# Rows gathered two tiles ahead of the transposes, with one more VectorE row, and one modulation unit accumulated in another stage

## The diff under test

In the combine stage the products of tiles t and t+1 now stand ahead of the turn of tile t-1, the last tile has two rows in TensorE's products and two written by VectorE, and the scaled x is written by VectorE instead of GpSimd. In layer 0, unit 5 of `w_mod` (the feed-forward gate) is accumulated in the up-projection rather than in the first projection; each unit there has six weight pieces instead of seven, and the first projection's two units begin after its second weight piece.

```diff
-    N, R, PK, HALF = NT * TOPK, (NT - 1) * TOPK, TOPK - 1, KD // 2
+    N, R, HALF = NT * TOPK, (NT - 1) * TOPK, KD // 2
+    PK = (TOPK - 1,) * (NT - 1) + (TOPK - 2,)
+    before = [sum(PK[:t]) for t in range(NT)]
...
             ahead.split(pool, g.ring, begin, 0, s["ah"])
-            pool.wait_ge(s["yg"], NT)
-            for t in range(NT):
-                pool.wait_ge(s["rs1"], t + 1)
-                nc.gpsimd.tensor_scalar(g.x[:, t, :], y[:, t, :], rs[:, 0, t:t + 1], None, ALU.mult).then_inc(s["x1"], 1)
...
             for t in range(NT):
                 bias(t)
-                for k in range(PK):
+                for k in range(PK[t]):
...
                 last.then_inc(s["acc"], 1)
-                if t:
-                    turn(t - 1)
+                if t >= 2:
+                    turn(t - 2)
+            turn(NT - 2)
             turn(NT - 1)
...
             for t in range(NT):
-                n = t * TOPK + PK
                 dve.wait_ge(s["acc"], t + 1)
-                dve.wait_ge(s["y"][n % R], 16 * (n // R + 1))
-                nc.vector.scalar_tensor_tensor(out=y[:, t, :], in0=yg[:, n % R, :], scalar=r.wk[:, t, PK:TOPK], in1=sums(t).rearrange("p h n -> p (h n)"),
-                                               op0=ALU.mult, op1=ALU.add).then_inc(s["row"], 1)
+                for k in range(PK[t], TOPK):
+                    n = t * TOPK + k
+                    dve.wait_ge(s["y"][n % R], 16 * (n // R + 1))
+                    if k > PK[t]:
+                        dve.wait_ge(s["row"], t + k - PK[t])
+                    held = y[:, t, :] if k > PK[t] else sums(t).rearrange("p h n -> p (h n)")
+                    nc.vector.scalar_tensor_tensor(out=y[:, t, :], in0=yg[:, n % R, :], scalar=r.wk[:, t, k:k + 1], in1=held,
+                                                   op0=ALU.mult, op1=ALU.add).then_inc(s["row"], 1)
...
             lows(NT - 2)
+            for t in range(NT):
+                nc.vector.tensor_scalar(g.x[:, t, :], y[:, t, :], rs[:, 0, t:t + 1], None, ALU.mult)
             dve.wait_ge(s["tr"], NT)
...
 def one_by_one(p):
-    u, at = divmod(p, 7)
-    return min(6 * KD, KD * u + min(KD, 2 * at + 2))
+    u, at = divmod(p, 6)
+    return min(7 * KD, KD * u + min(KD, 2 * at + 2))
...
-    rest = ModUnits(nc, g, [(g.mods[1], u) for u in (3, 4, 5)]) if l == 0 else None
+    rest = ModUnits(nc, g, [(g.mods[1], u) for u in (3, 4)]) if l == 0 else None
-    st.pj = Stream(linear_pieces([wi[c] for c in PJ_ORDER], KD), rest, evenly(3 * KD, 13))
+    st.pj = Stream(linear_pieces([wi[c] for c in PJ_ORDER], KD), rest, lambda p: min(2 * KD, -(-2 * KD * p // 13)))
-    st.fu = Stream(ffn_up_pieces(I["w_gu_2"][l]), ModUnits(nc, g, [(following, u) for u in range(6)]) if following else None, one_by_one)
+    st.fu = Stream(ffn_up_pieces(I["w_gu_2"][l]), ModUnits(nc, g, [(g.mods[1], 5)] + [(following, u) for u in range(6)]) if following else None, one_by_one)
```

More of the change, by code:

```diff
@@ L2653, in combine_stage @@
 def combine_stage(nc, g, I, r, ybuf, gate, gain, shift, dst, begin, ahead):
-    N, R, PK, HALF = NT * TOPK, (NT - 1) * TOPK, TOPK - 1, KD // 2
+    N, R, HALF = NT * TOPK, (NT - 1) * TOPK, KD // 2
+    PK = (TOPK - 1,) * (NT - 1) + (TOPK - 2,)
+    before = [sum(PK[:t]) for t in range(NT)]
     HI2, LO2 = slice(NE, 2 * NE), slice(2 * NE, 3 * NE)
     with Stage(nc, "cb", ["ldb", "ldg", "wp", "wf", "w3", "wt", "wfh", "wfl", "bh", "bl", "dg", "acc", "row", "m", "v", "yg", "sq1", "rt1", "rs1", "sq2", "q2", "rt2", "rs2",
-                          "rr", "xn", "tr", "fa", "fd", "hi", "lo", "x1", "ah"], pool_dma=[("y", R)]) as st:
+                          "rr", "xn", "tr", "fa", "fd", "hi", "lo", "ah"], pool_dma=[("y", R)]) as st:
         s = st.s
@@ L2669, in combine_stage @@
         wft = st.sb("wft", [3 * NE, SEQ], F32R)
-        dg = st.sb("dg", [P, NT, PK, P])
+        dg = st.sb("dg", [P, sum(PK), P])
         y = st.sb("y", [P, NT, D])
@@ L2703, in _ @@
                     pool.wait_ge(s["acc"], 1)
-                if n == R + PK:
+                if n == R + PK[0]:
                     pool.wait_ge(s["row"], 1)
@@ L2732, in _ @@
                 bias(t)
-                for k in range(PK):
+                for k in range(PK[t]):
                     n = t * TOPK + k
-                    pe.wait_ge(s["dg"], t * PK + k + 1)
+                    pe.wait_ge(s["dg"], before[t] + k + 1)
                     pe.wait_ge(s["y"][n % R], 16 * (n // R + 1))
                     for h in range(2):
-                        last = nc.tensor.matmul(sums(t)[:, h, :], dg[:, t, k, :], yg[:, n % R, h * BANK:(h + 1) * BANK], start=False, stop=k == PK - 1)
+                        last = nc.tensor.matmul(sums(t)[:, h, :], dg[:, before[t] + k, :], yg[:, n % R, h * BANK:(h + 1) * BANK], start=False, stop=k == PK[t] - 1)
                 last.then_inc(s["acc"], 1)
-                if t:
-                    turn(t - 1)
+                if t >= 2:
+                    turn(t - 2)
+            turn(NT - 2)
             turn(NT - 1)
@@ L2790, in diagonals @@
             def diagonals(t):
-                for k in range(PK):
-                    nc.vector.tensor_scalar(dg[:, t, k, :], g.ident[:, :], r.wk[:, t, k:k + 1], None, ALU.mult).then_inc(s["dg"], 1)
+                for k in range(PK[t]):
+                    nc.vector.tensor_scalar(dg[:, before[t] + k, :], g.ident[:, :], r.wk[:, t, k:k + 1], None, ALU.mult).then_inc(s["dg"], 1)
             def first_root(t):
@@ L2824, in _ @@
             for t in range(NT):
-                n = t * TOPK + PK
                 dve.wait_ge(s["acc"], t + 1)
-                dve.wait_ge(s["y"][n % R], 16 * (n // R + 1))
-                nc.vector.scalar_tensor_tensor(out=y[:, t, :], in0=yg[:, n % R, :], scalar=r.wk[:, t, PK:TOPK], in1=sums(t).rearrange("p h n -> p (h n)"),
-                                               op0=ALU.mult, op1=ALU.add).then_inc(s["row"], 1)
+                for k in range(PK[t], TOPK):
[6 more added lines that the diff above has]
+                                                   op0=ALU.mult, op1=ALU.add).then_inc(s["row"], 1)
                 if t:
                     first_root(t - 1)
-                dve.wait_ge(s["row"], t + 1)
+                dve.wait_ge(s["row"], t + TOPK - PK[t])
                 nc.vector.tensor_tensor(y[:, t, :], y[:, t, :], gate[:, 1, :], ALU.mult).then_inc(s["m"], 1)
```

## What the kernel has to compute

```python
# end of the first block: four expert rows per token, then the final norm
out = jnp.zeros((N + 1, D), jnp.float32).at[slot_tok].add(yb * slot_w[:, None])
x = x + gate * out[:N]
x = rmsnorm(x, final_norm_g)
# second block, each of two layers
cond = jax.nn.silu(c)
for l in range(DEPTH_2):
    mod = cond @ w_mod[l] + b_mod[l]                       # six units of 1024
    sh_a, sc_a, gt_a, sh_f, sc_f, gt_f = split_cols(mod, (D,) * 6)
    h = rms_norm(x, g_attn[l]) * (1 + sc_a) + sh_a
    proj = h @ w_in[l]                                     # first projection
    x = x + gt_a * (attention(proj) @ w_o[l])
    h = rms_norm(x, g_ffn[l]) * (1 + sc_f) + sh_f
    gate, up = split_cols(h @ w_gu[l], (FFN_HIDDEN, FFN_HIDDEN))
    x = x + gt_f * ((silu(gate) * up) @ w_down[l])
```

## Where the time went without the edit

| what | value |
|---|---|
| time, median of 3 runs | 3612.95 us (3605.78 to 3613.14) |
| time of the profiled execution | 3608.57 us |
| its span | 3606.8 us |
| granted TensorE clock, mean | 0.963 |
| busy: TensorE / VectorE / ScalarE / GpSimd | 92% / 73% / 54% / 18% |
| combine stage, to its last work | ends near 2220.1 us |
| first projection of layer 0 | begins at 2222.3 us |
| granted clock, 2168 to 2226 us / 2226 to 2325 us / 2530 to 2756 us | 0.76 / 0.97 / 0.98 |
| VectorE busy, 2226 to 2325 us / 2530 to 2756 us (part of the feed-forward's up-projection) | 81.31 us / 161.55 us |

### Profiler output for the unedited kernel

One profiled execution on the slowest core, in us unless ns is written; L12 is line 12 of the kernel. 1 busy time (PEld: TensorE's weight loads), 2 busy tenths in 40 slices (PEclk: granted clock), 3 DMA queues, 4 the chain that ended last, 5 costly groups with the idle time before them and its releaser, 6 DMA issues. The chain is left out here.

```text
span 3606.8 us, 46280 instructions
## 1 busy us (share of the span) xinstructions
PE 3322.5 (92%) x16672; PEld 2762.1 (77%) x16672; DVE 2630.5 (73%) x3178; ACT 1957.2 (54%) x2693; POOL 636.1 (18%) x611
## 2 busy tenths in 40 slices
PE   6969989997899999999999986989999988989999
PEld 4869987875688888888888864777787877868877
DVE  6868776955799999999999976776775247753323
ACT  6535443321788888888888864375322234742222
POOL 1036740000001010010101013183000014710000
PEclk8989999998899999999999998999999999999999
DMA  5354124732999999999999965411664321123321
GB/s 194 109 209 178 48 104 179 251 112 107 348 388 374 390 371 388 372 388 372 391 372 388 374 260 207 148 36 47 192 198 148 104 85 34 36 71 99 99 94 65
DMA packets 290859, 751.17 MB, mean 208 GB/s; under 512 B 35735, under 2 KB 161367, under 8 KB 237705
## 3 DMA queue, kind: packets, MB, share of 16 engines
q1 hardware_dynamic: 277336, 694.68, 52.9%
q0 software_dynamic: 8480, 36.71, 2.9%
q10 hardware_dynamic: 4896, 17.83, 1.2%
HBM read 697.65 MB, written 57.01 MB: 209 GB/s over the span
## 5 line engine op out<-in xcount | busy, mean ns | idle before, releaser
L2585 DVE TENSOR_TENSOR ex_WP_lo<-ex_W,ex_WP_hi 128x2048 fp32r<-128x2048 f32 x408 | 918.8, 2286 | 42.7 <-ACT ex_WP_hi L2509 38.3
L2509 ACT CAST ex_WP_hi<-ex_W 128x2048 fp32r<-128x2048 f32 x408 | 766.0, 1910 | 196.5 <-PE PS L75 171.7
L73 PE MATMUL PS<-ex_WP_hi,ex_xT_hi 128*128 128x512 f32 x1056 | 418.4, 396 | 11.6 <-DVE ex_xT_lo L2594 6.2
L75 PE MATMUL PS<-ex_WP_hi,ex_xT_lo 128*128 128x512 f32 x1056 | 412.6, 391 | 0.0
L74 PE MATMUL PS<-ex_WP_lo,ex_xT_hi 128*128 128x512 f32 x1056 | 412.2, 390 | 0.0
L2427 POOL COPY r_idc<-r_idx 128x1 uint32 x33 | 75.2, 2278 | 1041.4 <-PE PS L2440 1041.4
L73 PEld LDWEIGHTS PS<-ex_WP_hi,ex_xT_hi 128*128 128x128 f32 x1056 | 198.8, 188 | 64.6 <-issue 25.3
L73 PE MATMUL PS<-ex_WP_hi,ex_aT_hi 128*128 128x512 f32 x576 | 228.9, 397 | 10.1 <-DVE ex_aT_lo L2594 5.3
L75 PEld LDWEIGHTS PS<-ex_WP_hi,ex_xT_lo 128*128 128x128 f32 x1056 | 198.6, 188 | 41.9
L74 PEld LDWEIGHTS PS<-ex_WP_lo,ex_xT_hi 128*128 128x128 f32 x1056 | 199.0, 188 | 39.4
L75 PE MATMUL PS<-ex_WP_hi,ex_aT_lo 128*128 128x512 f32 x576 | 225.9, 392 | 0.0
(11 more groups left out here) (657 smaller groups left out, 8077.8 us busy)
## 6 DMA issues: line engine op xcount, KB each, us to landing
ex_W<-in_w_gate SPq DMA_DIRECT2D x136, 1024.0 KB, 7.3
ex_W<-in_w_up SPq DMA_DIRECT2D x136, 1024.0 KB, 7.6
ex_W<-in_w_down SPq DMA_DIRECT2D x136, 1024.0 KB, 8.0
ringb<-in_w_gu SPq DMA_DIRECT2D x88, 512.0 KB, 4.1
ringb<-in_w_mod SPq DMA_DIRECT2D x72, 512.0 KB, 4.6
ringa<-in_w_mod SPq DMA_DIRECT2D x56, 512.0 KB, 4.9
s_ybuf<-x_sb SPq DMA_DIRECT2D x3, 8192.0 KB, 26.0
ringb<-in_w_down SPq DMA_DIRECT2D x44, 512.0 KB, 3.3
```

The lines of the kernel that those rows point to most:

```text
L73: nc.tensor.matmul(out, lhs.hi, rhs.hi, start=start, stop=False)
L75: return nc.tensor.matmul(out, lhs.lo, rhs.hi, start=False, stop=stop)
L2509: nc.scalar.copy(WP.hi[:, c % RP], W[:, c % RAW]).then_inc(s["hi"], 1)
L2585: nc.vector.tensor_tensor(WP.lo[:, c % RP], W[:, c % RAW], WP.hi[:, c % RP].bitcast(F32), ALU.subtract).then_inc(s["lo"][c % RP], 1)
```

## Forecast, written ahead of the run

Idle TensorE in the combine stage and first projection was taken to lie on the path setting the end. 6 + 7.5 - 1.5 = 12 us saved, from 3612.95 us and profiled 3608.57 us, gave about 3599 us, range 3589 to 3608.

## On the chip

Faster: a run takes 0.58% less time than it did.

The changed kernel takes 3588.41 us (median of 4 runs, 3587.03 to 3589.47) against 3613.05 us before in the same session (3605.78 to 3614.72, 4 runs). The ratio is 0.9942, 95% interval 0.9928 to 0.9955: faster by 21 us, between 16 and 26 (the plain medians lie 24.6 us apart, inside that interval). The two profiled executions span 3585.9 and 3606.8 us, 20.9 us apart, and it is this difference that the traces can explain.

A forecast was written before the change was run, and what follows sets the result against it.

The forecast's parts named there:

- The combine stage, predicted 6 us: Combine stage: TensorE's products two tiles ahead and GpSimd's multiplications moved to VectorE were to save about 6 us.
- ScalarE become the limit: Combine stage: ScalarE, with about 8 us a tile, becomes the limit; last turn at 2206 us, against 2214.26 us before.
- GpSimd's four multiplications go: End of combine stage: GpSimd's 12.21 us, up to 2220.1 us, go; VectorE does them in some 3 us, giving that back.
- The first projection, predicted 7.5 us: First projection, layer 0: fewer accumulations ahead of VectorE's PSUM copy were to save about 7.5 us.
- The wait that I read: First projection: TensorE waited 7.6 us at once for a PSUM bank, copied late behind twelve accumulations.
- The rest of the stage is TensorE's own work and stays: First projection: beyond the 7.6 us bank wait, the remaining time was claimed to be TensorE's work and unchanged.
- five accumulations fewer ahead of the copy: First projection: seven instead of twelve; five at 1.9 us or more take away some 10 us, over the whole wait.
- The up-projection, predicted 1 to 2 us lost: Up-projection: eight more accumulations on VectorE and six pieces a unit were charged 1 to 2 us.
- a unit's first accumulation would wait a piece for the reduction of the unit before: Up-projection: VectorE's first accumulation of a unit may wait a piece for the reduction; within the 1 to 2 us charge.
- it costs the same in either stage: First projection and up-projection: the reduction of unit 5 was claimed to cost the same in either; no size given.
- VectorE's new work: Up-projection: eight accumulations were to add 15 us to VectorE, which had room, being 161.55 us busy of 226.
- my strongest case for a slower kernel: Up-projection: single accumulator blocks VectorE in seven units, splits 3 us late each, 21 us lost, 3621 us; slower given 0.06.

## Looking back

### Why the prediction was right in its direction and short in its size

The main cause of the measured 21 us is TensorE freed of two kinds of wait, each made by the place of work in an engine's order. In the combine stage the products of later tiles no longer stand behind a turn (transpose) that waits for ScalarE (11.4 us of the profiles); in the first projection the copies that free PSUM banks stand behind fewer accumulations of VectorE (11.7 us); the up-projection gives 2.8 us back. With the combine part alone the kernel took 0.9967 of its time before, with the moved unit alone 0.9976, together 0.9942.

I predicted 3599 us. The measured median of 3588.4 us lies 0.6 us under the lower end of my range, 3589 us, while the measured ratio applied to the former 3612.95 us gives 3592 us. The forecast sum was 12 us; the profiles show 20.9.

**The combine stage, predicted 6 us, measured 11.4 us.** The mechanism was right: with TensorE's order alone put back, the stage took 67.8 us instead of 56.6; with the order alone and the other two edits of the stage undone it took 55.5 us. With the old order the stage went round a loop. TensorE's products of a tile stood behind the turn of the tile two before it; VectorE's row of that tile waited for these products; VectorE computes the scale of a tile only behind the next tile's row; and ScalarE waited for that scale before it could write the scaled row that the next turn needs. So scaled rows came 12.8 and 12.9 us apart, and 7.4 us for the last one; with the new order they come 6.5, 9.8 and 7.4 us apart. The waits of VectorE and ScalarE in one such round of the kernel before:

```profile
2189.41 1.28 DVE L2828 SCALAR_TENSOR_TENSOR cb_y<-cb_yg,r_wk,PS 128x1024 f32<-128x1024 f32 x1 [7.21 <-PE PS L2738]
...
2191.11 0.29 ACT L2773 ACTIVATE cb_rt<-cb_q,eps 128x1 f32<-128x1 f32 x1 [6.23 <-DVE cb_q L2799]
```

The stretch from ScalarE's first scaled row to its last, in the windows view, before and after (the fourth engine is ScalarE), and ScalarE's two waits in it in the changed kernel:

```profile
2179.84:2213.04 33.20, 18.72 (x52) 10.59 (x52) 16.80 (x26) 21.48 (x50) 8.51 (x4) 0.78 0.25 99
```

```profile
2177.45:2201.18 23.73, 9.60 (x38) 5.70 (x36) 19.91 (x27) 21.51 (x50) 5.03 (x2) 0.71 0.40 158
```

```profile
2188.01 1.06 ACT L2768 ACTIVATE cb_xn<-cb_y 128x1024 f32<-128x1024 f32 x1 [0.50 <-DVE cb_y L2842]
...
2192.18 0.29 ACT L2772 ACTIVATE cb_rt<-cb_q,eps 128x1 f32<-128x1 f32 x1 [1.62 <-DVE cb_q L2798]
```

The size failed in two terms.
- I let ScalarE become the limit, with about 8 us of work a tile, and put the last turn at 2206 us. The limit was the right one: ScalarE was busy 21.51 of the 23.73 us, 7.2 us a tile, where it had been busy 21.48 of 33.20 us. The last turn came at 2202.40 us, 3.6 us sooner than I said. Of these, 0.5 us are the earlier start of the stage, 1.9 us lie ahead of the first scaled row (23.8 us after the stage's start instead of 25.6), and 1.2 us are ScalarE's three tiles, 23.7 us where my estimate leaves 25.0. The 1.9 us are not a gain of the new order: three kernels with the old order had their first row as early and a stage of 68.0 to 68.1 us. No kernel with the new order had it late, so what that would cost is open.

  The other 2.1 us between the two scaled rows are ScalarE's waits for VectorE. The last tile's products had all begun by 2184 us, but its row began at 2189.10 us, and the second row that the change gives VectorE there took 1.38 us more; in the kernel that keeps only the new order ScalarE's second wait was 0.24 us and the stage 55.5 us. Another reason is a VectorE product of two tensors in SBUF that took 3.28 us, against 1.23 us elsewhere, while GpSimd's split of the first weight piece took 3.30 us against 2.34 us. By the Trainium skill, SBUF — State Buffer, section "SBUF: two separate sides", VectorE and GpSimd share one pair of ports that is held as an exclusive lock for a whole instruction, also by a VectorE operation with two SBUF inputs against a GpSimd operation that reads SBUF; the trace agrees, with both of them stretched only where they meet. GpSimd's split ended at 2186.89 us, and VectorE's product, begun at 2184.69 us, ended 1.08 us behind it.
- I let GpSimd's four multiplications go and VectorE give some 3 us back for them. The two came out even: from the start of the last turn to the end of the stage it was 7.9 us in both kernels. VectorE did the four in 2.73 us, just behind the last turn, and its last work ended 7.1 us after that turn's start instead of 5.5 us; GpSimd's last multiplication, which had ended 5.9 us after it, was gone. In the five kernels where GpSimd multiplies, the next stage begins 2.1 to 2.2 us behind its end; in the three where it does not, 0.7 to 0.8 us behind VectorE's. Why the two gaps differ no run shows.

**The first projection, predicted 7.5 us, measured 11.7 us.** The wait that I read, 7.6 us for a PSUM bank, went, for the reason that I gave: the copy came 25.8 us after the stage's start instead of 35.7. By the Trainium skill, Perfetto Trace Analysis, section "Matmuls", groups of products should rotate through PSUM banks so that the copying of one overlaps the products of the next; here six banks rotated and TensorE still waited, because in VectorE's order the copy stood behind other work. The step that failed was the next one, "The rest of the stage is TensorE's own work and stays": it put at nothing what the table shows below its first line. From the starts of the products:

| TensorE's time beyond its steady pace, us | before | after |
|---|---|---|
| first wait for a bank | 7.8 | 0 |
| half clock after that wait (ten intervals in 4.4 us instead of 2.3) | 2.1 | 0 |
| two waits for the first weight splits | 1.5 | 0 |
| reduction of the unit that moved | 1.7 | 0 |
| second wait for a bank | 0.5 | 2.4 |
| half clock at the stage's beginning, beyond before's | 0 | 0.6 |

That makes 10.6 of the 11.7 us; 1.1 us stay unassigned. Behind the later wait of about 2.3 us the granted clock stayed full in the changed kernel; with the modulation unit moved and the old combine stage the same wait, 2.25 us, was followed by a granted clock of 0.57 over 4 us, eight products 0.43 us apart, which is 1.6 us of that kernel's 98.6 us. The Trainium skill, TensorE: Matmul & The Clock Gate, section "Wait — 56ns, not 53.3ns?", gives 426.7 ns from product to product at 1.2 GHz and 215.7 ns at 2.4 GHz for 512 columns; the trace agrees with the first (0.43 us) and shows 0.227 us for the second.

Two kernels with all 24 accumulations kept show which quantity counts. With the copies one weight piece sooner in the order the projection took 103.2 us, ratio 0.9977. With the accumulations begun one piece later it took 108.9 us, ratio 0.9993 (0.9984 to 1.0003): the first wait fell to 4.9 us and a later one rose to 3.2 us. In the first of these TensorE waited 3.8 us for the first weight split instead, and with the half clock behind it that cost 6.8 us; with the 1.5 us that these waits cost before in its place the stage would have taken some 98 us, an estimate from the starts of its products. That five accumulations fewer ahead of the copy bring it some 10 us sooner was right (seven instead of twelve, and 9.9 us), and it was worth the whole wait because eight were gone altogether. Each of the five took 2.2 us. The later begin that came with the change removes, by the timeline, the two waits for the first weight splits, since the stage's second weight piece is now split ahead of any accumulation (1.23 us at once, where it stood behind two accumulations of 4.34 and 2.24 us).

**The up-projection, predicted 1 to 2 us lost, measured 2.8.** I foresaw that a unit's first accumulation would wait a piece for the reduction of the unit before: VectorE waited 18.1 us for it in six waits, of which TensorE felt 0.7 us. The missed part is TensorE's reduction of the moved unit. That it costs the same in either stage was right, but I then entered it in neither term; it belongs with about +1.7 us here and -1.7 us in the projection, and leaves the sum alone. VectorE's new work was smaller than I said, 9.7 us for eight accumulations instead of 15 (its busy time grew by 10.6 us): I took a mean of 1882 ns over two kinds, one of about 2.2 us, whose tiles are addressed with a stride, and one of 1.28 us without, to which the moved unit belongs.

**The way to a slower kernel.** The single accumulator did block VectorE at every unit after the first, as my strongest case for a slower kernel had it, for at most 3.1 us at a time. But the weight splits were at most 0.4 us late, not the 3 us that it needed, because two split pieces lay ready when a wait began.

### What to carry to other kernels

Work that stands behind a wait in an engine's order waits too, though nothing else may hold it. Where an engine waits for a round trip through others (product, row, norm, scale, turn), count how much independent work it could have done in that time and put that ahead of the wait; the two-tile distance alone, with no instruction removed, took this stage from 68.0 to 55.5 us. Then ask which engine becomes the limit and what makes it wait: here ScalarE did, and a row moved to VectorE to spare TensorE cost it about 1 us.

Copies that free PSUM banks should stand ahead of background work in the copying engine's order, or the background work must be removed from that stage; putting it off by one piece only moved the wait to a later copy (3.2 us instead of 0.4). Price a wait of TensorE from the starts of the products around it, so that the clock after it is counted.

### What the runs showed of the hardware that was not expected

- The same 2.25 us wait of TensorE at the same place was followed by half clock in one kernel and by full clock in another (granted 0.57 and 1.00 over the 4 us behind it); the long wait of 7.6 us was followed by half clock in both kernels that had it.
- The first VectorE operation of a stage, a product with a scalar over 128x1024, took 4.34 us and in another kernel 7.75 us beside GpSimd's clearing of two 128x4096 tiles, and 2.10 us beside the same clearing where another VectorE operation went first. Behind the 7.75 us TensorE waited 3.8 us for a weight split.
- Four multiplications of a 128x1024 tile by a column took 12.21 us on GpSimd and 2.73 us on VectorE.
- The first part of the combine stage, up to the first row, varied between 14.1 and 16.3 us over five kernels with TensorE's old order, with the length of the stage unmoved (67.8 to 68.1 us). The granted clock over the first 13.2 us of the stage was 0.50 in the two with 16.2 and 16.3 us and 0.62 in the three with 14.1 to 14.4 us. A gain read at the first row would have been an accident.
